# Hybrid decoder step on one core: state tensors stored with the partition row outermost, and one state tile loaded in one run and copied

## The diff under test

The retention states have the key row outermost in device memory, inputs and outputs alike, so each partition's 4 KB are one run there. The convolution states have the tap outermost both in memory and in `xs`, so that a load or store of 30 taps is one run per partition (960 floats) on both sides; VectorE then reads and writes `xs` through a view with the tap at a stride of 32 floats. The samples' S5 states are loaded into the tile `hnew`, where they are one run per partition, and VectorE copies them into `hst`; the wait for that load moves from the later step to the copy. Arithmetic and amounts of data stay the same.

```diff
--- before.py
+++ after.py
@@ -279,7 +279,8 @@
         sigb = zone[:, 0:1056].rearrange("p (m t) -> p m t", m=4)
         xc = zone[:, 1056:2200].rearrange("p (m t) -> p m t", m=4)
         yg = work[:, 2112:3168].rearrange("p (m t) -> p m t", m=4)
-        xs = zone[:, 2200:3192].rearrange("p (m b k) -> p m b k", m=4, b=NS)
+        xs = zone[:, 2200:3192].rearrange("p (k m b) -> p m b k", m=4, b=NS)
+        xs_rows = zone[:, 2200:3192]
         cT = zone[:, 3192:4248].rearrange("p (m t) -> p m t", m=4)
         qT = zone[:, 4248:5304].rearrange("p (h t) -> p h t", h=HEADS)
         kT = zone[:, 5304:6360].rearrange("p (h t) -> p h t", h=HEADS)
@@ -1682,7 +1683,6 @@
 
                     for i in range(4):
                         evicted_by_act((l, "si", i))
-                    dve.wait_ge(h0_in, 16 * (l + 1))
                     if l > 0:
                         dve.wait_ge(hstate_out, 32 * l)
                     h0 = hst[:, :, :, NC:NC + NS]
@@ -1696,6 +1696,7 @@
                     add(hnew[:, :, :, :], hnew[:, :, :, :], si[:, :, :, NC + NS:NC + 2 * NS])
 
                 dve.wait_ge(h0_in, 16 * (l + 1))
+                link(dve.tensor_copy(hst[:, :, :, NC:NC + NS], hnew[:, :, :, :]))
                 link(dve.memset(hst[:, :, :, 0:1], 0.0))
                 for d in range(KD):
                     sweep(l, d - 2)
@@ -2047,7 +2048,7 @@
                         pool.wait_ge(s_out[b], 32 * l)
                     pool.wait_ge(st_out, 16 * l)
                 pool.dma_start(work[:, 0:1024], a["bc"][l]).then_inc(bc_in, 16)
-                pool.dma_start(hst[:, :, :, NC:NC + NS], a["h0"][l]).then_inc(h0_in, 16)
+                pool.dma_start(hnew[:, :, :, :], a["h0"][l]).then_inc(h0_in, 16)
                 ls = slice(l * GJ, (l + 1) * GJ)
 
                 link(pool.memset(pa[:, 0, 0, :], 1.0))
@@ -2091,15 +2092,15 @@
                 link(pool.memset(f32(kst_parts[0:STACK, :]), 0.0))
                 pool.memset(f32(vst_parts[0:STACK, :]), 0.0).then_inc(gb_ready, 1)
                 for b in range(2):
-                    pool.dma_start(states[b], a["sret"][l, b].rearrange("h d v -> d h v")).then_inc(s_in[b], 16)
+                    pool.dma_start(states[b], a["sret"][l, b]).then_inc(s_in[b], 16)
 
                 if l > 0:
                     pool.wait_ge(mm_done, DONE[(l - 1, "dn", 7)])
-                pool.dma_start(xs[:, :, :, 0:TAPS - 1], a["convst"][l]).then_inc(conv_state_in, 16)
+                pool.dma_start(xs_rows[:, 0:(TAPS - 1) * 4 * NS], a["convst"][l]).then_inc(conv_state_in, 16)
                 for h in range(HEADS):
                     pool.wait_ge(*out_of((l, "st", h)))
                 for b in range(2, 4):
-                    pool.dma_start(states[b], a["sret"][l, b].rearrange("h d v -> d h v")).then_inc(s_in[b], 16)
+                    pool.dma_start(states[b], a["sret"][l, b]).then_inc(s_in[b], 16)
                 for i in range(2):
                     pool.wait_ge(*out_of((l, "kk", i)))
                 link(mul(dd, ident[0:GP, 0:GP].unsqueeze(1).broadcast_to(few), dskip[:, l, :].unsqueeze(2).broadcast_to(few)))
@@ -2130,24 +2131,24 @@
                 for b in range(NS):
                     pool.wait_ge(*out_of((l, "oa", b)))
                     pool.wait_ge(*out_of((l, "ob", b)))
-                    pool.dma_start(a["ret_s"][l, b].rearrange("h d v -> d h v"), states[b % 4]).then_inc(s_out[b % 4], 16)
+                    pool.dma_start(a["ret_s"][l, b], states[b % 4]).then_inc(s_out[b % 4], 16)
                     if 1 <= b <= 4:
                         c = b - 1
                         pool.wait_ge(mm_done, DONE[(l, "os", c)])
                         pool.wait_ge(s_out[c], 16 * (2 * l + 1))
-                        pool.dma_start(states[c], a["sret"][l, c + 4].rearrange("h d v -> d h v")).then_inc(s_in[c], 16)
+                        pool.dma_start(states[c], a["sret"][l, c + 4]).then_inc(s_in[c], 16)
                     if b < 4:
                         for s in (2 * b, 2 * b + 1):
 
                             lo = before - s * G * GP
                             pool.dma_start(s5m[s * GP:(s + 1) * GP, 0:S * G * GP], kscr[:, lo:lo + S * G * GP]).then_inc(toep_in, 16)
 
-                pool.dma_start(a["ret_p"][l].rearrange("h d v -> d h v"), stst[:, :, :]).then_inc(st_out, 16)
+                pool.dma_start(a["ret_p"][l], stst[:, :, :]).then_inc(st_out, 16)
                 for m in range(4):
                     pool.wait_ge(*out_of((l, "ca", m)))
                 pool.wait_ge(conv_state_in, 16 * (l + 1))
                 pool.dma_start(a["conv_p"][l], xc[:, :, SEQ:SEQ + TAPS - 1]).then_inc(conv_state_out, 16)
-                pool.dma_start(a["conv_s"][l], xs[:, :, :, 1:TAPS]).then_inc(conv_state_out, 16)
+                pool.dma_start(a["conv_s"][l], xs_rows[:, 4 * NS:TAPS * 4 * NS]).then_inc(conv_state_out, 16)
                 pool.wait_ge(h_ready, l + 1)
                 pool.dma_start(a["h_p"][l], hfin[:, :, :]).then_inc(hstate_out, 16)
                 pool.dma_start(a["h_s"][l], hnew[:, :, :, :]).then_inc(hstate_out, 16)
@@ -2273,8 +2274,8 @@
     ], axis=1) for l in range(DEPTH)])
     f["h0"] = np.stack([np.stack([groups(x[n][l].transpose(1, 2, 0)) for n in ("state_s5_re", "state_s5_im")], axis=1)
                         for l in range(DEPTH)])
-    f["convst"] = np.stack([x["state_conv"][l].reshape(NS, TAPS - 1, 4, P).transpose(3, 2, 0, 1) for l in range(DEPTH)])
-    f["sret"] = x["state_ret"]
+    f["convst"] = np.stack([x["state_conv"][l].reshape(NS, TAPS - 1, 4, P).transpose(3, 1, 2, 0).reshape(P, -1) for l in range(DEPTH)])
+    f["sret"] = x["state_ret"].transpose(0, 1, 3, 2, 4)
     f["router"] = x["moe_router"][0].reshape(KD, P, NEXP).transpose(1, 0, 2)
 
 
@@ -2296,8 +2297,8 @@
     f["gfin"] = np.tile(x["norm_final_g"], (P, 1))
 
     outs = {"y": (T, D), "h_p": (DEPTH, P, 2, GJ), "h_s": (DEPTH, P, 2, GJ, NS),
-            "ret_p": (DEPTH, HEADS, P, DV), "ret_s": (DEPTH, NS, HEADS, P, DV),
-            "conv_p": (DEPTH, P, 4, TAPS - 1), "conv_s": (DEPTH, P, 4, NS, TAPS - 1)}
+            "ret_p": (DEPTH, P, HEADS, DV), "ret_s": (DEPTH, NS, P, HEADS, DV),
+            "conv_p": (DEPTH, P, 4, TAPS - 1), "conv_s": (DEPTH, P, (TAPS - 1) * 4 * NS)}
 
     nc = bacc.Bacc("TRN2", target_bir_lowering=False, num_devices=1)
     arrays, args = {}, {}
@@ -2320,6 +2321,8 @@
     h_p = [ungroup(o["h_p"][:, :, r]).reshape(DEPTH, 1, G, 64) for r in range(2)]
     h_s = [np.stack([ungroup(o["h_s"][:, :, r, :, b]) for b in range(NS)], axis=1) for r in range(2)]
     conv_p = o["conv_p"].transpose(0, 3, 2, 1).reshape(DEPTH, 1, TAPS - 1, 4 * P)
-    conv_s = o["conv_s"].transpose(0, 3, 4, 2, 1).reshape(DEPTH, NS, TAPS - 1, 4 * P)
-    return (y[None, :SEQ], y[SEQ:, None, :], h_p[0], h_p[1], o["ret_p"].reshape(DEPTH, 1, HEADS, P, DV), conv_p,
-            h_s[0], h_s[1], o["ret_s"], conv_s)
+    conv_s = o["conv_s"].reshape(DEPTH, P, TAPS - 1, 4, NS).transpose(0, 4, 2, 3, 1).reshape(DEPTH, NS, TAPS - 1, 4 * P)
+    ret_p = o["ret_p"].transpose(0, 2, 1, 3).reshape(DEPTH, 1, HEADS, P, DV)
+    ret_s = o["ret_s"].transpose(0, 1, 3, 2, 4)
+    return (y[None, :SEQ], y[SEQ:, None, :], h_p[0], h_p[1], ret_p, conv_p,
+            h_s[0], h_s[1], ret_s, conv_s)
```

## What the kernel has to compute

```python
# state_s5_re/im (DEPTH, 8, 32, 64)       state_ret (DEPTH, 8, 4, 128, 256)      state_conv (DEPTH, 8, 30, 512)
h_re = acc_re * h0r - acc_im * h0i + hs_re          # S5, h_s is the last of these
h_im = acc_re * h0i + acc_im * h0r + hs_im
...
new_state = (jnp.exp(c * log_gamma)[None, :, None, None] * state            # retention, 4 heads of 128 x 256
             + jnp.einsum("bhjd,bhjv->bhdv", k * k_decay, v))
...
xc = jnp.concatenate([buf.astype(glu.dtype), glu], axis=1)                  # convolution, 31 taps
...
return silu(yn), xc[:, -(CONV_K - 1):]
```

## Baseline

| | us |
|---|---|
| time before, median of 3 runs | 1994.8 (1992.23 to 1999.01) |
| the profiled execution, its time | 1989.37 |
| its span in the trace | 1987.6 |
| PE busy in the span | 1862.7 (94%) |
| DVE busy | 1556.9 (78%) |
| ACT busy | 1197.2 (60%) |
| POOL busy | 366.5 (18%) |
| share of the last-ending chain on POOL / on DMA | 8% / 4% |

### One profiled run, no edit

How to read it: one execution, slowest core, us unless ns; L and a number is a source line. 1 busy time by engine, 2 the same in 40 slices (tenths; PEclk the granted TensorE clock), 3 DMA queues, 4 the chain that set the end, 5 groups by cost and what they waited for, 6 DMA issues and landing times.

```text
span 1987.6 us, 31588 instructions
## 1 busy us (share of the span) xinstructions
PE 1862.7 (94%) x11792; PEld 1579.8 (79%) x11792; DVE 1556.9 (78%) x1767; ACT 1197.2 (60%) x1277; POOL 366.5 (18%) x469
## 2 busy tenths in 40 slices
PE   7877899999998986999999999999999999999995
PEld 6866699999998974999777777777777777777773
DVE  6987696556746965867588888888888888889885
ACT  4343455454434362555567777777676777777765
POOL 7986100059900043000000000000000000000000
PEclk8998899999999997999799999999999999999998
DMA  5546654555555639345599999999999999999996
GB/s 192 174 124 175 132 186 159 170 162 182 180 192 164 196 107 210 128 168 181 214 361 365 383 356 364 374 361 385 351 375 371 367 382 352 380 361 375 375 355 225
DMA packets 107107, 527.52 MB, mean 265 GB/s; under 512 B 22103, under 2 KB 23607, under 8 KB 63063
## 3 DMA queue, kind: packets, MB, share of 16 engines
q1 hardware_dynamic: 96727, 489.80, 67.2%
q0 software_dynamic: 9232, 35.35, 7.5%
q10 hardware_dynamic: 1056, 1.08, 0.2%
HBM read 505.69 MB, written 20.50 MB: 265 GB/s over the span
## 4 chain that ended last, share of the span: by engine, by line
PE 75%; POOL 8%; DVE 5%; DMA 4%; issue 4%; ACT 4%; DVEq 0%; ACTq 0%; POOLq 0%; SPq 0%
PE bank L641 23%; PE bank L643 23%; PE bank L642 23%; POOL s5m L2021 3%; DVE s5m_parts L1937 2%; POOL work L2021 1%; DMA out_ret_s<-zone 1%; PE bank L1013 1%; DMA zone<-in_sret 1%; DMA out_ret_s<-work 1%; PE bank L674 1%; ACT zone_parts L1378 1%; PE bank L967 1%; DVE ring_parts L1437 1%; POOL sq L2006 1%
## 5 line engine op out<-in xcount | busy, mean ns | idle before, releaser
L1937 DVE TENSOR_TENSOR s5m_parts<-s5m,ring_parts 128x2048 fp32r<-128x2048 f32 x228 | 519.4, 2287 | 78.7 <-ACT ring_parts L1378 78.1
L1378 ACT ACTIVATE ring_parts<-s5m 128x2048 fp32r<-128x2048 f32 x228 | 431.9, 1917 | 87.7 <-DMA s5m<-in_experts 84.4
L1437 DVE TENSOR_TENSOR ring_parts<-ring,ring_parts 128x1024 fp32r<-128x1024 f32 x238 | 314.3, 1325 | 199.3 <-ACT ring_parts L1072 167.6
L641 PE MATMUL bank<-uT_parts,ring_parts 128*128 128x264 f32 x1312 | 384.2, 293 | 25.3 <-DVE uT_parts L1454 16.2
L642 PE MATMUL bank<-uT_hi,ring_parts 128*128 128x264 f32 x1312 | 378.8, 289 | 0.0
L643 PE MATMUL bank<-uT_hi,ring_parts 128*128 128x264 f32 x1312 | 377.7, 288 | 0.0
L641 PE MATMUL bank<-s5m_parts,work_parts 128*112 128x512 f32 x896 | 359.2, 401 | 1.1 <-DVE table_parts L1929 1.1
L1072 ACT ACTIVATE ring_parts<-ring 128x1024 fp32r<-128x1024 f32 x238 | 251.1, 1056 | 158.4 <-PE bank L643 131.0
L1937 DVE TENSOR_TENSOR s5m_parts<-s5m,zone_parts 128x2048 fp32r<-128x2048 f32 x112 | 255.9, 2289 | 52.9 <-ACT zone_parts L1378 52.7
L641 PEld LDWEIGHTS bank<-uT_parts,ring_parts 128*128 128x128 f32 x1312 | 254.0, 194 | 32.8 <-issue 31.4
L642 PEld LDWEIGHTS bank<-uT_hi,ring_parts 128*128 128x128 f32 x1312 | 254.6, 194 | 0.1
(11 more groups left out here) (330 smaller groups left out, 3065.3 us busy)
## 6 DMA issues: line engine op xcount, KB each, us to landing
s5m<-in_experts SPq DMA_DIRECT2D x340, 1024.0 KB, 6.6
ring<-in_weights SPq DMA_DIRECT2D x238, 512.0 KB, 3.3
work<-in_sret POOLq DMA_DIRECT2D x8, 512.0 KB, 7.1
zone<-in_sret POOLq DMA_DIRECT2D x8, 512.0 KB, 8.5
out_ret_s<-work POOLq DMA_DIRECT2D x8, 512.0 KB, 8.5
s5m<-kscr POOLq DMA_DIRECT2D x16, 256.0 KB, 9.9
out_ret_s<-zone POOLq DMA_DIRECT2D x8, 512.0 KB, 9.2
xT<-in_xT SPq DMA_DIRECT2D x1, 1056.0 KB, 5.5
```

The lines of the kernel that those rows point to most:

```text
L641: pe.matmul(out, left[0], right[1], start=first, stop=False)
L1378: act.activation(high_slot(c), slot(c, s5m), ACT.Copy).then_inc(high_done, 1)
L1437: dve.tensor_tensor(weights(c, ring_parts), weights(c, ring), f32(weights_hi(c)), ALU.subtract).then_inc(low_done, 1)
L1937: dve.tensor_tensor(slot(c, s5m_parts), slot(c, s5m), f32(high_slot(c)), ALU.subtract).then_inc(low_done, 1)
```

## On the chip

New time over old: 0.997, so close to no change.

The kernel after takes 1989.49 us (median of 20 runs, 1982.85 to 1994.91), the kernel before 1995.79 us in the same comparison (20 runs, 1990.23 to 2008.58): a ratio of 0.997, interval 0.9956 to 0.9983, so 6 us less with 3 to 9 us inside the interval. Repeated on another occasion the ratio was 0.9972 (0.9956 to 0.9988).

The account below looks back on a forecast made before the run. TensorE was taken to bound most of the span, with the chain waiting for the retention states' DMA in two stretches of about 35 us. Savings of 3 + 1.1 + 1 = 5 us gave 1990 us, range 1980 to 1997.

Parts of the forecast that it names:

- The dips to 41 to 200 GB/s are the copies', not the 1 KB runs': Contended stretch of states' stores and loads: rate dips come from S5 matrix copies into 16 partitions, which the change leaves alone.
- Its rival, that the 1 KB runs make the dips: Same stretch: dips belong to the 1 KB runs, so transfers shrink by a quarter, about 1979 us; no separate chance given.
- Longer runs give about 5%, 3 us in all: Retention states' transfers on the chain: 4 KB runs save about 5% of 31 us DMA waiting, 1.5 us a layer.
- The S5 issue stands ahead of POOL's chain: 1.1 us saved: Layer 0: the scattered S5 load's issue, 1.72 us, gets cheaper (one run a partition costs 0.58 us), saving 1.1 us.
- Cheaper issues of states: 1 us: Two or three state issues a layer lie on the path; cheaper issuing saves 0.5 us each layer, 1 us.
- The convolution transfers and VectorE's strided taps are harmless: Convolution issues and landings lie off the path; the copy and strided taps cost VectorE under 1 us where it waits anyway.
- The prediction's way to a slower kernel: Strided taps and the new copy's earlier wait delay states' updates and stores, 2 to 4 us a layer, 2001 us; slower 0.10.

## Review

### Why the prediction was right, and where its steps missed

The prediction was 1990 us, 5 us less than before, from three terms: 3 us from faster transfers of the retention states, 1.1 us from the cheaper S5 issue, 1 us from cheaper issues of states. The kernel took 1989.49 us. The direction and the place of the gain were right; one term did not arrive, one was by the timed runs too small, and one side part was misjudged. That the sum came within a microsecond is luck in part: the two errors cancelled.

**The main cause.** The gain of 6 us comes from the retention states' transfers in the two stretches, one a layer, where the DMA engines are the limit (their share was 0.96 between 174 and 212 us, before) and where the copies of the S5 matrix to 16 partitions are in flight with them. Runs show both conditions. With the retention part undone and the rest of the change kept, the kernel took 1999.1 us, a ratio of 1.0031 (1.0015 to 1.0046) to the kernel before, where the whole change has 0.997 (0.9956 to 0.9983). And with the copies cut from 256 to 32 KB each, which leaves out most of the S5 matrix, the kernel before took 1967.89 us and the kernel after 1969.98 us, in four runs each: the gain was gone. The states' transfers on the chain of layer 0 were then still slower in the kernel before (12.5 against 9.4 us), but the stretch was as short, 27.15 against 27.48 us, with VectorE's updates on the chain behind them.

The traces agree, roughly, as one stretch of one kernel varies by 6 us (37.2 and 43.1 us for the kernel before in two executions). Four stretches of the kernel before average 37.7 us and 30.7 us of all 16 engines for the bytes on POOL's queue; four of the kernel after 35.6 and 28.0 us. That is 2.1 us a layer, 4.2 us for both. With the convolution part and 1 KB runs, four stretches average 40.3 and 32.2 us; with the retention part alone, two average 35.8 and 29.0 us. So the retention part takes 1.9 us off a stretch where the convolution part is absent and 4.7 us where it is there. Whether the speed of the transfers or the cheaper issues behind them does it was not separated, as the two change together in every run; but POOL is busy for only 12.7 of the 37.2 us of layer 0's stretch before.

**"The dips to 41 to 200 GB/s are the copies', not the 1 KB runs'": right in the main.** With the copies cut in the kernel after, the stretch of layer 0 went from 38.0 to 27.5 us, what was left on POOL's queue ran at 352 GB/s, and the kernel took 20 us less. Of 40 slices of that stretch, 13 were below 200 GB/s with the full copies and 7 with the short ones, so some dips have another cause. Its rival, that the 1 KB runs make the dips and transfers would shrink by a quarter (1979 us), fell. The Trainium skill, page "SBUF — State Buffer", section "Door 1: The DMA port swizzle", states that partitions 0 to 15 reach 4 of 16 ports and gives 104 GB/s measured for such a transfer. The traces agree in kind: slices of the stretch before fall to 109 and 118 GB/s and one of them to 41, and the copies' part of it works out at 163 GB/s with other transfers beside them. No run here has such a copy alone.

**"Longer runs give about 5%, 3 us in all": the mechanism right, the size if anything too small.** The prediction took the price from the GB/s in a stretch with loads alone and read 1 KB runs there as 318 to 414 GB/s, leaving out a slice at 279. The first seven slices at full rate average 340 GB/s before and 392 GB/s after, 15% apart. Two state loads issued together landed in 4.7 us with 1 KB runs, in 4.0 us with 4 KB, in 5.1 us with 512 B. The engines' share of time moved less: the four retention loads and the convolution load of layer 0 took 56.6% of 17 us before and 52.8% with the retention part alone, 7% less; the 40.5% after owe more to the convolution load. At the end, the timed gain of 6 us less some 1 us for cheaper issues on the chain leaves 5 us for the transfers, where the prediction had 3; the stretches, 4.2 us shorter in all, leave 3.3 us, and where the rest lies is not shown. The Trainium skill, page "DMA: Bandwidth & Descriptors", section "Why small descriptors are slow (HBM only)", names a fixed overhead of about 3 cycles per packet beside 32 bytes a cycle. An estimate from that page, if each run were a packet: 35 cycles for each of four 1 KB pieces against 131 for one of 4 KB, 7% more. This trace does not show the runs as packets, though: it counts 720 of them in that stretch with runs of 512 B, 1 KB and 4 KB alike. So the price of short runs is measured here, and its cause is not shown.

**"The S5 issue stands ahead of POOL's chain: 1.1 us saved": wrong.** The issue did shrink from 1.72 to 0.55 us, but the next copy on POOL grew from 0.19 to 1.19 us, and at 88.57 us both kernels were at the same instruction at the same time. Without the long issue ahead of it the copy starts beside an operation of VectorE's over 128 x 1024 values and ends at 17.15 us, 0.06 us after it; before, it started at 16.98 us, when that operation had ended at 16.94 us. The second trace of the kernel after has the same, 17.01 and 16.96 us. The Trainium skill, page "SBUF — State Buffer", section "SBUF: two separate sides", states that GpSimd and VectorE take a shared pair of ports by an exclusive lock and that the loser blocks for the whole instruction. The trace fits that with the 1.00 us by which the copy grew; no run here took VectorE's work away to prove it.

**"Cheaper issues of states: 1 us": right in size, not measured alone.** A load's issue went from 0.77 to 0.55 us and a store's from 0.81 to 0.57 us. One of each stands on the chain in a layer, some 0.5 us, 1 us in both layers. With the copies cut short, where the issues were cheaper by as much, the kernel after was not faster, so what this term is worth at the end is not shown.

**"The convolution transfers and VectorE's strided taps are harmless": half right.** The store of the convolution states landed in 6.3 instead of 16.5 us, and PE did as much beside it as before; off the path, as said. VectorE's multiply over the strided taps went from 0.41 or 0.42 to 0.61 or 0.62 us (once 0.92) in layer 0, four times a layer, and the new copy takes 0.29 us. The prediction's way to a slower kernel, that these delay the states' updates and hence their stores, was not taken: VectorE's first update in layer 0 starts 1.4 us later (158.50 and 159.89 us), but the first store is issued 0.6 us earlier (174.71 and 174.09 us). But the convolution and S5 parts without the retention part cost 6 us (1999.1 us), and the convolution part alone had 1997.98 us, ratio 1.0012 (0.9996 to 1.0029). Both traces show the long stretch in layer 1, 41.6 and 43.0 us against 35.6 and 35.1 us in two traces of the kernel before.

**What stays open.** Why the convolution part brings the long form of the stretch about: a shift of a microsecond or so in when the states' transfers start against the weights' and the copies' is likely, but was only argued. The retention part alone took 1990.94 us but had a ratio of 0.9993 (0.9976 to 1.001) to the kernel before, where 1.9 us less in each stretch would make 0.998; whether it carries the whole gain without the other parts is not settled. And 512 B runs, dearer in each load, took 1992.5 us, ratio 0.9985 (0.9969 to 1.0002), where an effect of run length alone would have cost time; its traced execution was its slowest, 2000.86 us, and had stretches of 45.1 and 37.2 us. So beside the rest of the change the retention part is needed for the gain, and the contention is; the size of the effect in a given kernel also depends on how the transfers happen to meet.

### What to carry to other kernels

Where a chain waits for DMA, look at the share of the engines' time that the bytes take and not only at GB/s, and ask what else is in the queue: here eight copies a layer to 16 partitions cost 20 to 26 us, and the layout of the states 6 us that were gone once those copies were small. Time saved on GpSimd ahead of arithmetic that runs beside VectorE's need not arrive. Parts of a change do not add up: the convolution and S5 parts cost 6 us alone and nothing that could be measured beside the retention part (1989.5 us with them, 1990.9 us without). So each part is timed with the others in place, against a second copy of the kernel before.

### What was not expected of the hardware

The same program took 37.2 and 43.1 us over the same DMA-bound stretch in two executions, with nearly equal bytes on GpSimd's queue (7.77 and 7.84 MB) and a first transfer equal to 0.02 us. An issue on GpSimd cost 0.55 us with one run per partition, 0.77 us with four, 0.91 to 0.94 us with eight and 1.7 us for the convolution and S5 states in their scattered layout, while the bytes were the same or fewer.
